# TensorE's order in a pipelined attention: scores behind the projection, and the values products of two units side by side

## The chip, the cores and the metric

The kernel runs on one core of a Trainium2 chip. The metric is the device time of one execution in microseconds (us), lower is better; the time given is the median of three runs.

## The reference

One encoder layer for 512 tokens of width 1024: a mixer of two groups of eight attention heads, a LayerNorm, a mixture of 32 experts of which each token uses two, and a second LayerNorm. The part that the change touches is the mixer:

```python
def hybrid_mixer(x, w_in, w_out, rel_bias):
    proj = x @ w_in
    qa, ka, va, qc, kc, vc = jnp.split(proj, cuts, axis=-1)
    ya = stick_breaking_attention(heads(qa), heads(ka), heads(va))
    yc = chunked_rel_attention(heads(qc), heads(kc), heads(vc), rel_bias)
    return jnp.concatenate([merge(ya), merge(yc)], axis=-1) @ w_out
```

The stick-breaking heads weigh a key by sigmoid(z) times the product of sigmoid(-z) over the keys between it and the query (a scan over the keys). The other heads use a softmax with a relative-position bias.

## The kernel before

Five engines run their own instruction lists and meet on semaphores. TensorE runs its list strictly in the order written by hand in `block.tensor`.

**Attention.** Heads are taken two at a time: `PAIRS` = 8 pairs, the first four stick-breaking, the last four softmax. A pair has four units (`UNITS`), one for each block of 128 queries, the longest first: a unit with o = 0 has 512 keys, o = 1 has 384, o = 2 has 256, o = 3 has 128. There are `ALL` = 32 units u, and `parts(u)` gives pair i, place o, block b and kind. `DELAY` = 2. For each unit TensorE does four things:

- `scores(u)` (L1235): query by key products, two matmuls into one pair of PSUM banks `SC`. It waits until unit u-1's scores have been read out of that pair (`s_z`).
- `turn(u)` (L1248): transposes the finished weights `Z` into `TR`, 2(b+1) transposes. It waits for the finished weights (`s_p`) and until the last turned weights were copied out of `TR` (`s_wT`).
- `combine(u)` (L1261): the values products, 2(b+1) matmuls of the turned weights `wT` with `values`, into `YT`. It waits for `wT` (`s_wT`).
- `project_step` (L1224): a part of the projection of the next pair's keys (steps 0 to 7) and queries (steps 8 to 15), three matmuls a step, `STEPS` = 4 steps a unit, so 12 matmuls of 128x512. Each half waits for its weight chunk, split into a high and a low part (`s_lo`).

In the last pair there is nothing more to project, and `early_out` (L1294) takes the projection's place in the first two units: six matmuls each of the output projection. The second one waits for weight chunk 25 (`s_lo`).

**The other engines, for a stick-breaking unit.** ScalarE (L619 on) copies the turned weights of unit u-2 to `wT`, then computes sigmoid(-z) into `fail` (L635) and sigmoid(z) into `Z` (L639) from the scores, then, at o = 0 and o = 2, the high part of a weight chunk (L586). GpSimd (L484 on) masks the diagonal block of `fail` and of `Z` (L489), then, at o = 0 and o = 2, computes the low part of that chunk (L478). VectorE (L787 on) scans `fail` (L794) and multiplies `Z` by it (L799), which sets `s_p`. At o = 1 it also copies the next keys out of PSUM (L783); at o = 2 it also splits the pair before into high and low parts (`pair_out`, L830), for which it waits for all of that pair's values products (`s_pv`).

**For a softmax unit.** VectorE adds the bias (L807), takes the maximum (L814) and negates it, ScalarE does the exponentials (L647), VectorE the reciprocal and the scaling (L827), which sets `s_p`. VectorE ends one unit before it begins the next. ScalarE's high part at o = 0 stands behind the exponentials of that unit; GpSimd's low part follows it.

**After the attention** the output projection, the first LayerNorm, the router and the experts follow; the expert weights arrive by DMA on SP's queue, in a ring of seven experts. SP waits for the last values product (`s_pv`, L390) before it asks for the last four output chunks and for experts 0 to 3.

Of the kernel before, what the change touches and what calls it, by code (L numbers as in the profile page):

```python
# [32 lines left out]
def build(nc, x, w_in, w_out, rel_bias, ln1_g, ln1_b, w_group, b_group, w_expert, b_expert,  # L33
# [41 lines left out]
    with ExitStack() as ctx:  # L75
# [234 lines left out]
        ALL = PAIRS * UNITS  # L310
        FIRST_SOFT = PAIRS_SB * UNITS
        DELAY = 2
# [3 lines left out]
        def parts(u):  # L316

            i, o = u // UNITS, u % UNITS
            return i, o, ORDER[o], STICK if i < PAIRS_SB else SOFT
# [865 lines left out]
        def _(pe):  # L1185
# [38 lines left out]
            def project_step(i, step):  # L1224

                if step < KD:
                    if step == 0 and i > 0:
                        pe.wait_ge(s_k, i)
                    project(PK, FIRST_QK + 2 * i, 0, slice(step, step + 1), s_pk)
                else:  # L1230
                    if step == KD and i > 0:
                        pe.wait_ge(s_q, i)
                    project(PQ, FIRST_QK + 1 + 2 * i, 1, slice(step - KD, step - KD + 1), s_pq)

            def scores(u):  # L1235
                i, o, b, kind = parts(u)
                if o == 0:
                    pe.wait_ge(s_q, i + 1)
                    pe.wait_ge(s_k, i + 1)
                if u >= 1:  # L1240
                    pe.wait_ge(s_z, u)
                for h in range(2):
                    own = slice(h * DH, (h + 1) * DH)
                    mm = nc.tensor.matmul(SC[:, h, 0:W[b]], q_f[own, i % 2, b * P:(b + 1) * P],
                                          k_f[own, i % 2, 0:W[b]], start=True, stop=True)
                mm.then_inc(s_sc, 1)

            def turn(u):  # L1248

                i, o, b, kind = parts(u)  # L1250
                pe.wait_ge(s_p, u + 1)
                if u >= 1:
                    pe.wait_ge(s_wT, u)
                first = S - W[b] if kind == STICK else 0
                for h in range(2):
                    for j in range(b + 1):
                        mm = nc.tensor.transpose(TR[h][:, j * P:(j + 1) * P],  # L1257
                                                 Z[:, u % 2, h, first + j * P:first + (j + 1) * P], ident[:, :])
                mm.then_inc(s_tr, 1)

            def combine(u):  # L1261

                i, o, b, kind = parts(u)
                pe.wait_ge(s_wT, u + 1)
                if o == 0 and i >= 2:
                    pe.wait_ge(s_yTl, i - 1)
                for j in range(b + 1):
                    for h in range(2):
                        own = slice(h * DH, (h + 1) * DH)
                        mm = nc.tensor.matmul(YT[i % 2][own, b * P:(b + 1) * P],  # L1270
                                              values[:, j, i * P + h * DH:i * P + (h + 1) * DH],
                                              wT[:, u % 2, h, j * P:(j + 1) * P], start=(j == 0), stop=(j == b))
                mm.then_inc(s_pv, 1)
# [20 lines left out]
            def early_out(c):  # L1294
                pe.wait_ge(s_lo, FIRST_OUT + c + 1)
                if c == 0:
                    pe.wait_ge(s_q, PAIRS)
                    pe.wait_ge(s_k, PAIRS)
                out_products(EARLY_TILE, c)

            for u in range(ALL):
                i, o, b, kind = parts(u)
                if u >= DELAY:
                    turn(u - DELAY)
                scores(u)
                if i + 1 < PAIRS:
                    for step in range(STEPS * o, STEPS * (o + 1)):
                        project_step(i + 1, step)
                elif o < EARLY_CHUNKS:
                    early_out(o)  # L1310
                if u >= DELAY:
                    combine(u - DELAY)
            for u in range(ALL - DELAY, ALL):
                turn(u)
                combine(u)
# [219 lines left out]
```

## Time and profile before

| what | value |
|---|---|
| median of 3 runs | 609.51 us (609.0 to 616.18) |
| span of the profiled execution | 613.3 us |
| mean granted TensorE clock | 0.936 of full speed |
| TensorE matmuls busy | 511.7 us (83%) |
| VectorE, ScalarE, GpSimd busy | 266.6, 159.2, 150.5 us |
| the attention's units on TensorE | from 73.6 to 241.2 us |

The profiled execution is 3.8 us above the median and within the three runs. A busy share is an average over stages: in the attention TensorE stands nearly always at work, in the last third the expert weights' DMA does.

### The profile page before, as it was taken

The numbers are of one execution on the slowest core, as the hardware profiler recorded it, in microseconds if no ns is written. First come the engines' busy times: TensorE is split into PE (matmuls) and PEld (weight loads), VectorE is DVE, ScalarE is ACT, GpSimd is POOL, SyncE is SP. The second block draws the span as 40 slices with busy tenths as digits, with TensorE's granted clock in tenths as the row PEclk, the third lists the DMA queues.
The fourth block names the chain that finished last, engine by engine and source line by source line (L and its number), as shares of the span: only waits on it lengthen the run. The fifth ranks groups of instructions, "written<-read, shape, count | busy, mean of one in ns | idle before, by whom it ended". The sixth has DMA issues, their size and how long they took to land.

```text
span 613.3 us, 7932 instructions
## 1 busy us (share of the span) xinstructions
PE 511.7 (83%) x3060; PEld 341.6 (56%) x3060; DVE 266.6 (43%) x434; ACT 159.2 (26%) x312; POOL 150.5 (25%) x129
## 2 busy tenths in 40 slices
PE   4999999999999977998528996788888887878692
PEld 4887776677667745886425553455444444544340
DVE  3300187779566645006522763332333231336167
ACT  4221445454544533225200111111111010111132
POOL 3433445535131310440010231111111111121000
PEclk9999999999999977999757998998888898999897
DMA  6433223932112133589940149999999999999743
GB/s 243 135 103 97 75 69 131 262 101 69 34 36 69 45 137 128 201 302 405 386 168 26 39 132 418 416 415 418 417 415 417 416 415 416 417 417 418 290 161 137
DMA packets 53239, 144.12 MB, mean 235 GB/s; under 512 B 11014, under 2 KB 27414, under 8 KB 45008
## 3 DMA queue, kind: packets, MB, share of 16 engines
q1 hardware_dynamic: 48160, 134.40, 57.0%
q0 software_dynamic: 5040, 9.18, 4.4%
q8 instruction: 26, 0.43, 0.3%
q14 instruction: 13, 0.11, 0.1%
HBM read 135.45 MB, written 16.27 MB: 247 GB/s over the span
## 4 chain that ended last, share of the span: by engine, by line
PE 39%; issue 8%; DMA 7%; DVE 6%; ACT 1%; SPq 0%; DVEq 0%; POOLq 0%
PE bank L1400 17%; PE bank L1427 8%; DMA gate_w<-in_w_gate 6%; PE bank L1388 2%; PE bank L1196 2%; PE bank L1198 2%; PE bank L1197 2%; PE bank L1402 2%; DMA xe<-h_rows,idx_all 1%; PE bank L1344 1%; PE bank L1413 1%; DVE hx L1158 1%; DVE xeT L1010 0%; DVE xeT L1014 0%; DVE hx L867 0%
## 5 line engine op out<-in xcount | busy, mean ns | idle before, releaser
L1400 PE MATMUL bank<-gate_w,xeT 128*64 128x256 f32 x512 | 133.1, 419 | 44.9 <-issue 42.1
L1402 PE MATMUL bank<-up_w,xeT 128*64 128x256 f32 x512 | 133.6, 420 | 0.0
L1400 PEld LDWEIGHTS bank<-gate_w,xeT 128*64 128x64 f32 x512 | 75.0, 152 | 82.4 <-issue 56.7
L478 POOL TENSOR_TENSOR w_lo<-raw,w_hi 128x1024 fp32r<-128x1024 f32 x32 | 80.6, 2520 | 131.4 <-ACT w_hi L586 131.4
L1402 PEld LDWEIGHTS bank<-up_w,xeT 128*64 128x64 f32 x512 | 74.9, 152 | 0.0
L1023 DVE TENSOR_TENSOR silu_hid<-silu_hid,bank 64x256 f32<-64x256 f32 x32 | 13.5, 423 | 136.4 <-ACT silu_hid L709 136.4
L1427 PE MATMUL bank<-down_w,hidT 128*64 128x512 f32 x256 | 61.4, 599 | 1.8 <-issue 1.8
L709 ACT ACTIVATE silu_hid<-bank 64x256 f32<-64x256 f32 x32 | 12.0, 376 | 186.1 <-PE bank L1402 186.1
L1196 PE MATMUL bank<-xT_hi,w_hi 128*128 128x512 f32 x128 | 53.6, 418 | 0.8 <-ACT values L605 0.8
L1198 PE MATMUL bank<-xT_lo,w_hi 128*128 128x512 f32 x128 | 50.7, 396 | 0.0
L1197 PE MATMUL bank<-xT_hi,w_lo 128*128 128x512 f32 x128 | 50.5, 395 | 0.0
L586 ACT ACTIVATE w_hi<-raw 128x1024 fp32r<-128x1024 f32 x32 | 33.8, 1057 | 62.7 <-PE bank L1198 47.8
L516 POOL DMA_INDIRECT xe<-h_rows,idx_all x16 | 16.9, 1058 | 100.8 <-PE bank L1388 89.5
L794 DVE TENSOR_TENSOR_SCAN fail<-fail 128x512 f32<-128x512 f32 (+3 forms) x32 | 27.0, 883 | 24.1 <-POOL fail L489 23.8
L719 ACT ACTIVATE y_rows<-bank 64x512 f32<-64x512 f32 x32 | 18.9, 591 | 67.0 <-PE bank L1427 64.4
L1196 PEld LDWEIGHTS bank<-xT_hi,w_hi 128*128 128x128 f32 x128 | 24.0, 188 | 17.9 <-issue 11.4
L526 POOL DMA_INDIRECT expert_rows<-y_rows,idx_all x15 | 14.7, 982 | 78.2 <-DVE y_rows L1041 73.8
L626 ACT ACTIVATE wT<-bank 128x512 f32<-128x512 f32 (+3 forms) x64 | 24.3, 432 | 36.2 <-PE bank L1257 35.8
L1041 DVE COPY y_rows<-bank 64x512 f32<-64x512 f32 x32 | 22.2, 694 | 20.6 <-PE bank L1427 20.2
L1427 PEld LDWEIGHTS bank<-down_w,hidT 128*64 128x64 f32 x256 | 17.5, 136 | 23.6 <-issue 20.1
L1196 PE MATMUL bank<-w_hi,yT_hi 128*128 128x512 f32 x64 | 26.4, 413 | 4.3 <-POOL w_lo L478 4.3
L1270 PE MATMUL bank<-wT,values 128*64 128x128 f32 x320 | 25.5, 290 | 4.2 <-ACT wT L626 4.2
(165 smaller groups left out, 795.4 us busy)
## 6 DMA issues: line engine op xcount, KB each, us to landing
gate_w<-in_w_gate SPq DMA_DIRECT2D x32, 1024.0 KB, 24.9
up_w<-in_w_up SPq DMA_DIRECT2D x32, 1024.0 KB, 24.6
down_w<-in_w_down SPq DMA_DIRECT2D x32, 1024.0 KB, 24.1
raw<-in_w_in SPq DMA_DIRECT2D x24, 512.0 KB, 3.9
expert_rows<-xe SPq DMA_DIRECT2D x1, 4096.0 KB, 15.1
raw<-in_w_out SPq DMA_DIRECT2D x8, 512.0 KB, 3.4
hx<-in_x SPq DMA_DIRECT2D x4, 512.0 KB, 5.2
h_rows<-hx SPq DMA_DIRECT2D x4, 512.0 KB, 11.4
```

Of the source, the lines that this page charges most:

```text
L478: nc.gpsimd.tensor_tensor(w_lo[:, slot, :], raw[:, slot, :], w_hi[:, slot, :].bitcast(F32), ALU.subtract).then_inc(s_lo, 1)
L586: nc.scalar.activation(w_hi[:, slot, :], raw[:, slot, :], ACT.Copy).then_inc(s_hi, 1)
L626: ins = nc.scalar.activation(wT[:, u % 2, h, 0:W[b]], TR[h][:, 0:W[b]], ACT.Copy)
L794: ins = nc.vector.tensor_tensor_scan(f, f, f, 1.0, ALU.mult, ALU.min)
L1041: nc.vector.tensor_copy(y_rows[half(h), D // 2:], DN[h][1]).then_inc(s_yd, 1)
L1196: nc.tensor.matmul(dst, a_hi, b_hi, start=start, stop=False)
L1197: nc.tensor.matmul(dst, a_lo, b_hi, start=False, stop=False)
L1198: return nc.tensor.matmul(dst, a_hi, b_lo, start=False, stop=stop)
L1270: mm = nc.tensor.matmul(YT[i % 2][own, b * P:(b + 1) * P], values[:, j, i * P + h * DH:i * P + (h + 1) * DH], wT[:, u % 2, h, j * P:(j + 1 ...
L1400: nc.tensor.matmul(GATE[h], xeT[:, m % 2, c, half(h)], gate_w[r][:, c, :], start=(c == 0), stop=(c == KD - 1))
L1402: mm = nc.tensor.matmul(UP[h], xeT[:, m % 2, c, half(h)], up_w[r][:, c, :], start=(c == 0), stop=(c == KD - 1))
L1427: mm = nc.tensor.matmul(DN[q][j], hidT[:, q, b, :], down_w[r][:, b, j * 512:(j + 1) * 512], start=(b == 0), stop=(b == FB - 1))
```

## The change

Inside the loop over the units the projection (or the early output products) now comes before the scores, and the values products come behind the scores, for two units at once, behind every second unit. Nothing else differs: the same instructions, waits, buffers and delays.

```diff
                 if u >= DELAY:
                     turn(u - DELAY)
-                scores(u)
                 if i + 1 < PAIRS:
                     for step in range(STEPS * o, STEPS * (o + 1)):
                         project_step(i + 1, step)
                 elif o < EARLY_CHUNKS:
                     early_out(o)
-                if u >= DELAY:
+                scores(u)
+                if u % 2 == 0 and u >= DELAY:
+                    if u > DELAY:
+                        combine(u - DELAY - 1)
                     combine(u - DELAY)
+            combine(ALL - DELAY - 1)
             for u in range(ALL - DELAY, ALL):
                 turn(u)
                 combine(u)
```

So unit u, u even, ends with the values products of units u-3 and u-2; unit u, u odd, ends with its scores.

## Rows read from the trace of the kernel before

**Rows 1.** Busy time by engine in one stick-breaking and one softmax pair
```profile
core 0: us, PE busy (x) PEld busy (x) DVE busy (x) ACT busy (x) POOL busy (x), PEclk, DMA share, GB/s
94.00:114.50 20.50, 20.50 (x126) 14.13 (x125) 15.81 (x15) 10.54 (x20) 10.73 (x10) 1.00 0.63 231
176.00:196.50 20.50, 20.50 (x126) 14.13 (x125) 12.84 (x28) 10.23 (x27) 4.80 (x2) 1.00 0.17 52
```
**Rows 2.** The chain that ended last, in time: start us, us, what
```profile
240.51 0.69 PE bank L1270 x4
...
309.53 7.48 DMA xe<-h_rows,idx_all
```
**Rows 3.** Timeline of TensorE in the second pair: start us, us, instruction, count
```profile
92.57 1.13 PE L1244 MATMUL bank<-k_f,q_f 64*128 64x512 f32 x4
93.63 0.50 PE L1196 MATMUL bank<-xT_hi,w_hi 128*128 128x512 f32 x1
...
96.63 0.66 PE L1270 MATMUL bank<-wT,values 128*64 128x128 f32 x8
97.22 0.44 PE L1257 MATMUL bank<-ident,Z 128*128 128x128 f32 x2
97.58 0.92 PE L1244 MATMUL bank<-k_f,q_f 64*128 64x384 f32 x4
98.43 0.50 PE L1196 MATMUL bank<-xT_hi,w_hi 128*128 128x512 f32 x1
...
101.43 0.44 PE L1270 MATMUL bank<-wT,values 128*64 128x128 f32 x4
101.80 1.09 PE L1257 MATMUL bank<-ident,Z 128*128 128x128 f32 x8
102.82 0.70 PE L1244 MATMUL bank<-k_f,q_f 64*128 64x256 f32 x4
```
**Rows 4.** Timelines of GpSimd and VectorE, units 0 and 1 of pairs
```profile
96.77 3.28 POOL L478 TENSOR_TENSOR w_lo<-raw,w_hi 128x1024 fp32r<-128x1024 f32 x1
...
79.67 1.34 DVE L799 TENSOR_TENSOR Z<-Z,fail 128x1024 f32<-128x1024 f32 x1
...
97.90 3.23 DVE L799 TENSOR_TENSOR Z<-Z,fail 128x1024 f32<-128x1024 f32 x1
...
103.45 0.96 DVE L799 TENSOR_TENSOR Z<-Z,fail 128x768 f32<-128x768 f32 x1
```
**Rows 5.** Timelines of GpSimd and VectorE, unit 2 of the second pair
```profile
106.02 2.73 POOL L478 TENSOR_TENSOR w_lo<-raw,w_hi 128x1024 fp32r<-128x1024 f32 x1 [0.55 <-ACT w_hi L586]
...
106.63 2.67 DVE L799 TENSOR_TENSOR Z<-Z,fail 128x512 f32<-128x512 f32 x1
```
**Rows 6.** Timeline of VectorE, unit 0 of a softmax pair
```profile
175.75 1.23 DVE L807 TENSOR_TENSOR Z<-bank,bias 128x1024 f32<-128x1024 f32 x1 [2.14 <-PE bank L1244]
...
180.23 0.88 DVE L827 TENSOR_SCALAR Z<-Z,pinv 128x512 f32<-128x512 f32 x2
```
**Rows 7.** Timeline of TensorE, first scores and last pair, with idle before
```profile
73.55 1.13 PE L1244 MATMUL bank<-k_f,q_f 64*128 64x512 f32 x4 [0.89 <-ACT q_f L613]
...
215.57 1.13 PE L1244 MATMUL bank<-k_f,q_f 64*128 64x512 f32 x4
...
224.41 0.80 PE L1196 MATMUL bank<-w_hi,yT_hi 128*128 128x512 f32 x1 [4.32 <-POOL w_lo L478]
...
227.27 0.69 PE L1270 MATMUL bank<-wT,values 128*64 128x128 f32 x4
...
238.23 1.12 PE L1270 MATMUL bank<-wT,values 128*64 128x128 f32 x8 [2.40 <-ACT wT L626]
```
**Rows 8.** Timeline of VectorE, units 29 and 30 in the last pair
```profile
222.02 0.95 DVE L807 TENSOR_TENSOR Z<-bank,bias 128x768 f32<-128x768 f32 x1
...
225.96 0.75 DVE L827 TENSOR_SCALAR Z<-Z,pinv 128x384 f32<-128x384 f32 x2
230.82 0.69 DVE L807 TENSOR_TENSOR Z<-bank,bias 128x512 f32<-128x512 f32 x1 [4.12 <-PE bank L1244]
```
**Rows 9.** Busy time and granted clock (PEclk) behind two idle stretches
```profile
225.00:228.00 3.00, 3.00 (x11) 1.74 (x10) 0.91 (x3) 0.72 (x4) 0.00 (x0) 0.50 0.90 306
396.00:400.00 4.00, 1.15 (x12) 0.86 (x13) 0.94 (x2) 0.54 (x1) 0.90 (x1) 1.00 1.03 418
```

## The prediction

> **What bounds the kernel now.** I read three views. First the table of busy time by stretch: in a stick-breaking pair and in a softmax pair alike TensorE is busy 20.50 of 20.50 us at full clock, while no other engine passes 15.81 [rows 1]. So the attention's seven pairs with a projection are bound by TensorE's list itself, and everything the other engines do for a unit is hidden behind the two units that stand between its scores and its turn. Second, the timelines, to see how much of that cover is left over, because the change shortens it. Third, the chain that ended last: it starts with the attention's last values product at 240.51 and runs through the gather of token rows at 309.53 (a DMA that needs the router's result) to the end [rows 2]. Expert weights are asked for when slots of the ring come free, and that clock too starts with the attention's end. I therefore carry a shift of the attention's end to the end of the kernel one to one.
>
> **What TensorE's pieces cost.** I take starts, because the matmuls' ends overlap. Scores of 512 keys: 93.63 - 92.57 = 1.06 us; of 384: 98.43 - 97.58 = 0.85; so 0.21 less for each 128 keys: 0.63 and 0.42. Projection, 12 matmuls: 96.63 - 93.63 = 3.00. Values products: 97.22 - 96.63 = 0.59 for 8, 101.80 - 101.43 = 0.37 for 4, so 0.055 each and 0.15 for the change of kind; 0.81 for 12, 1.03 for 16. Turn: 0.36 for 2, 102.82 - 101.80 = 1.02 for 8, so 0.11 each; 0.58 and 0.80 for 4 and 6 [rows 3]. A pair sums to 2.96 + 12.0 + 2.80 + 2.76 = 20.5, which is the 20.50 of [rows 1]: no waits are in it.
>
> **What the edit removes.** Two units' values products side by side save one change of kind, 0.15 us, for every two units: 0.3 a pair, about 2 us in all if TensorE never waits. The new neighbours (turn before projection, scores before turn, scores before values) do not occur in the trace. Every change of kind there costs 0.14 to 0.21 by the fits above; I take the same for the new ones, with 0 and 0.3 as ends. On the path that remains this is about 2 us either way. No DMA is moved: the pieces are matmuls and semaphore waits only. SP's waits (for the last query projection and for the last values product) keep their order and come later or earlier with TensorE.
>
> **What the edit takes away: cover.** Before, two projections, two values products, one turn and one scores lie between the end of scores(u) and turn(u). After, it is one projection, one turn, one scores and one double values product. I walk one pair, with t = 0 at the end of the scores of its 512-key unit.
>
> Unit 0. Scores ended at 93.63, and the product that completes the weights at 97.90 + 3.23 = 101.13: 7.50 us. That product would take 1.34 (79.67, the first pair); here it stands still until GpSimd's low part, 96.77 + 3.28 = 100.05, is over, and ends 1.08 later [rows 4]. All of this hangs on the scores, so it shifts with them and 7.50 stays. TensorE now arrives at turn(0) after values 1.26 (0.81 + 0.59 less 0.14), turn(3) of the pair before 0.36, projection 3.00, scores 0.85: 5.47. It waits about 2.1 us, to 7.57. Behind it on TensorE's list stand the projection, the next scores and the values products, and behind these all other engines, so nothing covers the wait.
>
> The Trainium skill, "SBUF — State Buffer", section "Who interferes with whom", says of VectorE and GpSimd that an instruction that starts first keeps the shared port and the other fully blocks. By that rule a product that starts before the low part would pay nothing, which is the second rival below; the rows show the low part first.
>
> Unit 1. Its product ended at 103.45 + 0.96 = 104.41, 10.78 after unit 0's scores [rows 4]; turn(1) comes at about 7.57 + 1.02 + 3.00 + 0.63 + 1.26 = 13.5. No wait.
>
> Unit 2. Scores end at 102.82 + 0.63 = 103.45 [rows 3], the product at 106.63 + 2.67 = 109.30, again held by a low part (106.02 + 2.73) [rows 5]: 5.85. About 0.33 of it was ScalarE still copying turned weights, which now lies earlier; 5.5 remain. TensorE arrives after 1.26 + 0.80 + 3.00 + 0.42 = 5.48: a wait of 0.1 (0.45 if the 0.33 stay).
>
> The pair: turn(0) at 7.57, scores(2) end at 7.57 + 1.02 + 3.00 + 0.63 = 12.22, turn(2) at 17.8, next pair's t = 0 at 17.8 + 0.58 + 3.00 + 1.06 = 22.45. Against 20.50 that is 1.95 more.
>
> Softmax pairs. Unit 0's weights are done at 180.23 + 0.88 = 181.11, and its scores ended 0.12 before 175.75, so 5.48 [rows 6]; TensorE arrives at 5.47. A tie: waits of some 0.25 in a pair eat the 0.3 that is saved. I take -0.05 a pair.
>
> **The sum.** Start: now TensorE idles 0.89 until the query copy and ends the first scores at 73.55 + 1.06 = 74.61 [rows 7]; after, the projection fills that idle time and the first t = 0 is at 76.46. No values products precede, and the low part of that time is done early, so unit 0 needs only 5.4: turn(0) at 81.9, scores(2) end at 86.6, turn(2) at 92.1, the second pair's t = 0 at 96.75, against 93.63: +3.1. Three stick-breaking periods: 3 x 1.95 = +5.9. Three softmax periods: -0.15. In the last of them only six early output matmuls stand ahead of the scores (half of 2.8, and 0.19), not the 3.00 of a projection: -1.4. So the last pair's t = 0 is 7.4 later than its 215.57 + 1.06 = 216.63 [rows 7].
>
> Last pair. The second early output part waits for its chunk until 224.41, t + 7.78, and ends at 227.27, t + 10.64, at half clock (0.50) [rows 7, 9]. Before, scores(29) were sent ahead of it, and VectorE worked on unit 29 under the wait; now they come behind it, at t + 12.15 with 1.5 for scores at half clock. VectorE needs 226.71 - 222.02 = 4.7 for unit 29 and starts unit 30 at t + 17.0, where it was at 230.82, t + 14.2 [rows 8]. From there the order of work is the same: +2.8.
>
> Total 3.1 + 5.9 - 0.15 - 1.4 + 2.8 = +10.2 us. Against the profiled execution 613.3 + 10.2 = 623.5; it ran 3.8 above the median, and against the median 609.5 + 10.2 = 619.7, 1.7% slower.
>
> **The rivals.**
>
> Clock falls in each stall: slower still. The granted clock fell to 0.50, the 1.2 GHz level, after an idle stretch of 4.32 [rows 7, 9], and the 8 values products behind 2.40 idle took 1.12 where 0.66 is usual [rows 3, 7]. Against it: behind 2.85 idle in the experts' stage the clock stayed 1.00 [rows 9], and the new stall is 2.1 us behind dense work. If it falls, at least the 2.86 us from 224.41 to 227.27 go at half speed, 1.4 lost; at most all of the turn, projection and scores behind the stall, whose matmuls take 4.1 at full speed, so 4.1 lost. Four times this is 6 to 16; the middle gives +11, so 631. The Trainium skill, "TensorE: Matmul & The Clock Gate", Part 1, states that idle time returns the array to the lower of its two levels, which is this rival. I give it 0.17.
>
> No stall (not slower). The place is turn(0) of each stick-breaking pair. If the product starts before GpSimd's low part it is not held, the weights are ready at about 5.4, TensorE arrives at 5.47 and nothing waits; the point from which it decides is the low part starting later than the scan's end. Then the start is +1.1, six periods give -0.3 each, the last pair -1.4 and +2.8: +0.7, so 610.2. Against it: the high part is queued right behind the sigmoids and nothing in the edit delays it. 0.13.
>
> Gains without losses: no stall, and the last pair's chain hidden as well: -2, so 607.5. The wait at 224.41 speaks against it, since the scores behind it cannot start. 0.04, and 0.04 for worse stalls than any of these.
>
> **How the numbers follow.** My forecast has 0.62, with a range of its own from 616 to 624 (the 2 us of the changes of kind, 0.35 a pair at turn(2), 1 us of the last pair). To leave no more than 2 in 10 outside, the range takes in most of the no-stall case and a clock that falls in some stalls: 611 to 630. About 2% (12.2 us) is what a measurement of this kernel can tell from no change. The forecast lies 2 us below that bound, so a third of its weight is beyond it: slower 0.40, with the clock's case. Faster by 2% would need over half of all changes of kind to vanish: 0.03. Same: 0.57.
>
> **What the profile would show.** Right: TensorE idle about 2 us ahead of L1257 x8 once in each stick-breaking pair, released by VectorE L799; a period of 22.4 there and 20.4 to 20.5 in softmax pairs; 6 us idle ahead of the second early output part; the attention ending near 251.4. Wrong: no idle ahead of L1257; L799 of 1.3 instead of 3.2; half clock inside the pairs; or an end of the kernel that does not shift with the attention's.

## The result and the profile after

The changed kernel took 629.2 us (median of 5 runs, 624.1 to 630.3) against 609.3 us: 1.032 times the kernel before, 95% interval 1.029 to 1.035, or +20.0 us. The forecast was slower, 619.7 us, with a range from 611 to 630. Direction and range held; the size was half of what came. The range held narrowly, 0.8 us from its upper end, and the prediction had given its largest chance, 0.57, to a change of less than 2%; slower by more had 0.40. Executions of one kernel differ here by several microseconds, with the clock that TensorE is granted in its stalls and in the router, so below the two profiles are compared stage by stage, and each kernel has a second profiled execution.

Busy time in four stretches of the changed kernel (columns as in [rows 1]: the engines' busy time, then the granted clock, DMA share and GB/s; of the scores and values products the trace lists two matmuls for each one in the kernel): a stick-breaking pair with half clock in it, one without, a softmax pair, and the last pair.

```profile
95.90:119.40 23.50, 21.07 (x127) 15.16 (x125) 15.80 (x15) 10.42 (x19) 10.70 (x10) 0.93 0.69 235
...
142.90:164.95 22.05, 19.60 (x127) 14.06 (x125) 15.82 (x15) 11.81 (x20) 10.71 (x10) 1.00 0.17 48
...
186.90:208.80 21.90, 19.93 (x127) 14.10 (x126) 12.67 (x27) 9.77 (x27) 4.72 (x2) 1.00 0.15 49
...
230.80:256.90 26.10, 15.61 (x107) 10.50 (x105) 11.75 (x26) 8.88 (x27) 2.34 (x1) 0.80 0.35 141
```

Where [rows 1] had 20.50 busy of 20.50, TensorE now idles about 2.4 us in every stick-breaking pair and 2.0 in every softmax pair. Its timeline in two stick-breaking pairs, the first with half clock behind the stall, the second without:

```profile
100.27 0.92 PE L1244 MATMUL bank<-k_f,q_f 64*128 64x384 f32 x4
103.36 1.09 PE L1257 MATMUL bank<-ident,Z 128*128 128x128 f32 x8 [2.17 <-DVE Z L799]
104.20 0.66 PE L1196 MATMUL bank<-xT_hi,w_hi 128*128 128x512 f32 x1
104.66 0.63 PE L1197 MATMUL bank<-xT_hi,w_lo 128*128 128x512 f32 x1
...
108.72 0.70 PE L1244 MATMUL bank<-k_f,q_f 64*128 64x256 f32 x4
...
114.95 0.66 PE L1257 MATMUL bank<-ident,Z 128*128 128x128 f32 x4 [0.25 <-DVE Z L799]
115.36 0.47 PE L1196 MATMUL bank<-xT_hi,w_hi 128*128 128x512 f32 x1
...
150.45 1.09 PE L1257 MATMUL bank<-ident,Z 128*128 128x128 f32 x8 [2.18 <-DVE Z L799]
154.28 0.70 PE L1244 MATMUL bank<-k_f,q_f 64*128 64x256 f32 x4
```

The stall stands ahead of the 512-key unit's turn, 2.17 us, released by VectorE's product: the place, the releaser and the size that the prediction named. From that turn to the next scores it is 5.36 us in the first of the two pairs and 3.83 in the second: matmuls of 0.63 instead of 0.40 mark the half clock, which costs 1.5 us; the granted clock was 0.50 from 105 to 107 us. GpSimd's low part and the product that waits for it, in the first of these pairs:

```profile
98.97 3.25 POOL L478 TENSOR_TENSOR w_lo<-raw,w_hi 128x1024 fp32r<-128x1024 f32 x1
...
100.10 3.20 DVE L799 TENSOR_TENSOR Z<-Z,fail 128x1024 f32<-128x1024 f32 x1
```

They are the 3.28 and 3.23 of [rows 4], only later. In a softmax pair (its 512-key scores end at 186.88) VectorE, GpSimd and TensorE show three waits that the prediction did not have:

```profile
191.47 0.88 DVE L827 TENSOR_SCALAR Z<-Z,pinv 128x512 f32<-128x512 f32 x2
...
192.26 2.35 POOL L478 TENSOR_TENSOR w_lo<-raw,w_hi 128x1024 fp32r<-128x1024 f32 x1 [9.55 <-ACT w_hi L586]
...
192.65 1.06 PE L1257 MATMUL bank<-ident,Z 128*128 128x128 f32 x8 [0.44 <-ACT wT L626]
...
194.76 0.47 PE L1196 MATMUL bank<-xT_hi,w_hi 128*128 128x512 f32 x1 [1.04 <-POOL w_lo L478]
...
204.77 0.47 PE L1196 MATMUL bank<-xT_hi,w_hi 128*128 128x512 f32 x1 [0.49 <-POOL w_lo L478]
```

The weights of the 512-key unit are done at 192.35, 5.47 after the scores, as the prediction read. The projection waits for the low part of its own chunk, 1.04 and 0.49, and the turn for ScalarE's copy of the turned weights before, 0.44. In the last pair, TensorE and VectorE:

```profile
228.24 0.47 PE L1196 MATMUL bank<-w_hi,yT_hi 128*128 128x512 f32 x1 [2.04 <-issue]
...
229.77 1.13 PE L1244 MATMUL bank<-k_f,q_f 64*128 64x512 f32 x4
...
238.60 0.80 PE L1196 MATMUL bank<-w_hi,yT_hi 128*128 128x512 f32 x1 [6.09 <-POOL w_lo L478]
...
241.46 1.65 PE L1244 MATMUL bank<-k_f,q_f 64*128 64x384 f32 x4
...
243.15 0.96 DVE L807 TENSOR_TENSOR Z<-bank,bias 128x768 f32<-128x768 f32 x1 [6.85 <-PE bank L1244]
...
256.49 0.44 PE L1270 MATMUL bank<-wT,values 128*64 128x128 f32 x4 [0.54 <-ACT wT L626]
```

The wait ahead of the second early output part grew from 4.32 [rows 7] to 6.09, and VectorE now idles 6.85 through it. The attention ends at 256.93, where it ended at 241.20.

### The profile page after: what moved, and what is told of

Its sections match the earlier page's. It is cut to its first block, busy times and chain, and to the rows that moved or that the text cites. A ratio compares the mean times of both kernels' runs of the same rounds, so it can differ in the third digit from the quotient of the medians.

```text
span 622.3 us, 7932 instructions
## 1 busy us (share of the span) xinstructions
PE 506.0 (81%) x3060; PEld 341.1 (55%) x3060; DVE 265.5 (43%) x434; ACT 157.4 (25%) x312; POOL 150.7 (24%) x129
## 4 chain that ended last, share of the span: by engine, by line
PE 38%; issue 7%; DMA 7%; DVE 6%; ACT 1%; SPq 0%; DVEq 0%; POOLq 0%
PE bank L1403 16%; PE bank L1430 8%; DMA gate_w<-in_w_gate 6%; PE bank L1391 2%; PE bank L1196 2%; PE bank L1198 2%; PE bank L1197 2%; PE bank L1405 2%; DMA xe<-h_rows,idx_all 1%; PE bank L1347 1%; PE bank L1416 1%; DVE hx L1158 1%; DVE xeT L1010 0%; DVE xeT L1014 0%; DVE hx L867 0%
## 5 line engine op out<-in xcount | busy, mean ns | idle before, releaser
L1403 PE MATMUL bank<-gate_w,xeT 128*64 128x256 f32 x512 | 131.0, 414 | 41.7 <-issue 39.0
L1405 PE MATMUL bank<-up_w,xeT 128*64 128x256 f32 x512 | 131.5, 415 | 0.0
L1197 PE MATMUL bank<-xT_hi,w_lo 128*128 128x512 f32 x128 | 51.8, 405 | 0.0
L1257 PE MATMUL bank<-ident,Z 128*128 128x128 f32 x160 | 25.6, 294 | 10.8 <-DVE Z L799 9.5
L1041 DVE COPY y_rows<-bank 64x512 f32<-64x512 f32 x32 | 22.2, 694 | 21.9 <-PE bank L1430 18.1
L647 ACT ACTIVATE Z<-Z,nnear 128x512 f32<-128x512 f32 (+3 forms) x32 | 17.7, 555 | 52.9 <-DVE nnear L816 52.9
L1430 PEld LDWEIGHTS bank<-down_w,hidT 128*64 128x64 f32 x256 | 17.5, 136 | 23.6 <-issue 20.1
```

The lines of the kernel that those rows point to most:

```text
L1041: nc.vector.tensor_copy(y_rows[half(h), D // 2:], DN[h][1]).then_inc(s_yd, 1)
L1197: nc.tensor.matmul(dst, a_lo, b_hi, start=False, stop=False)
L1257: mm = nc.tensor.transpose(TR[h][:, j * P:(j + 1) * P], Z[:, u % 2, h, first + j * P:first + (j + 1) * P], ident[:, :])
L1403: nc.tensor.matmul(GATE[h], xeT[:, m % 2, c, half(h)], gate_w[r][:, c, :], start=(c == 0), stop=(c == KD - 1))
L1405: mm = nc.tensor.matmul(UP[h], xeT[:, m % 2, c, half(h)], up_w[r][:, c, :], start=(c == 0), stop=(c == KD - 1))
L1430: mm = nc.tensor.matmul(DN[q][j], hidT[:, q, b, :], down_w[r][:, b, j * 512:(j + 1) * 512], start=(b == 0), stop=(b == FB - 1))
```

## The experiments

**The same two kernels again.**

> The changed kernel once more, for a second profiled execution. In the first, the clock fell behind two of the three 2.17 us stalls (1.5 us each), and the stage from the last values product to the end took 365.4 us, with the router at full clock. If the half clock depends on the moment and not on the kernel, the stalls stay 2.17 to 2.18, the number of them with half clock behind them is 0 to 3, each such pair is 23.5 us long and each other one 22.0; attention ends between 255 and 258.5; the later stage differs by up to 8 us from the first execution. If the clock depends on the kernel alone, all of these repeat within 0.3 us.

> The kernel before once more, for a second profiled execution. The attention has no idle stretch of over 1 us before the last pair, so its periods repeat at 20.50 and it ends at 241 within 1 us. The stage behind it was 372.1 us in the first; if its length is a matter of the moment, it lies anywhere from 364 to 374.

Measured: 630.1 us for the changed kernel (ratio 1.030, 1.019 to 1.041), and 1.003 (0.996 to 1.010) for the kernel before against itself. The profiled executions had spans of 628.2 and 605.7 us; the attention ended at 261.04 and 238.54, and what follows took 367.16 us in both. So between these two all of the 22.5 us lies in the attention. Two expectations missed: the kernel before ended its attention 2.5 us earlier than 241, with its last pair 23.65 us long instead of 25.63, and the changed kernel later than 258.5. The stalls repeat; the clock behind them does not repeat exactly. Timeline of TensorE in the second execution of the changed kernel, second pair:

```profile
100.52 0.92 PE L1244 MATMUL bank<-k_f,q_f 64*128 64x384 f32 x4
103.61 1.97 PE L1257 MATMUL bank<-ident,Z 128*128 128x128 f32 x8 [2.18 <-DVE Z L799]
105.23 0.78 PE L1196 MATMUL bank<-xT_hi,w_hi 128*128 128x512 f32 x1
...
230.00 0.77 PE L1196 MATMUL bank<-w_hi,yT_hi 128*128 128x512 f32 x1 [2.04 <-issue]
```

Here the turn itself runs at half clock, and so does the early output part behind the 2.04 us; the clock fell behind all three 2.18 us stalls (periods 23.44, 23.61 and 23.58 us), in the first execution behind two of three. Distances from one pair's 512-key scores to the next give the bill, second executions, with the terms of the prediction's sum:

| stretch | before | after | difference | predicted |
|---|---|---|---|---|
| kernel's start to the second pair's scores | 91.90 | 95.04 | +3.1 | +3.1 |
| three stick-breaking periods | 61.5 | 70.6 | +9.1 | +5.9 |
| two softmax periods | 41.0 | 43.8 | +2.8 | -0.1 |
| softmax period into the last pair | 20.5 | 23.3 | +2.8 | -1.5 |
| last pair's scores to the attention's end | 23.7 | 28.2 | +4.6 | +2.8 |
| sum | | | +22.5 | +10.2 |

Between the first two executions the same differences were +2.2, +7.6, +2.8, +1.5 and +1.5, in all +15.7.

**Each half of the change alone.** The first keeps the values products behind every unit, the second keeps the scores ahead of the projection; both diffs are against the changed kernel.

```diff
                 scores(u)
-                if u % 2 == 0 and u >= DELAY:
-                    if u > DELAY:
-                        combine(u - DELAY - 1)
+                if u >= DELAY:
                     combine(u - DELAY)
-            combine(ALL - DELAY - 1)
```

> Only the scores are moved behind the projection; the values products follow every unit as before. Theory (lost cover): the stall ahead of turn of the 512-key unit stays, 2.4 us in each stick-breaking pair (arrival 0.59 + 0.36 + 3.00 + 0.85 + 0.37 = 5.2 after the scores, weights ready at 7.5), the softmax pairs stay near 22 us, and the attention ends 14 to 17 us later than the 241.2 of the kernel before; time about 3% above before. Rival (the pairing of the values products is what costs, because wT and YT come free late): attention ends near 241 and the time is that of before within 0.5%.

Measured: ratio 1.040 (1.031 to 1.049). The stall ahead of the same turn is 2.47 us, three times of three with half clock behind it (this profiled execution, 644.6 us, was the slowest of four):

```profile
104.26 1.97 PE L1257 MATMUL bank<-ident,Z 128*128 128x128 f32 x8 [2.47 <-DVE Z L799]
105.88 0.78 PE L1196 MATMUL bank<-xT_hi,w_hi 128*128 128x512 f32 x1
```

Stick-breaking periods are 23.6 to 23.8 us, softmax periods 21.9, and the attention ends at 262.2, later than the 255 to 258 expected. The scores' new place alone costs as much as the whole change, and perhaps a little more.

```diff
                     turn(u - DELAY)
+                scores(u)
                 if i + 1 < PAIRS:
...
                     early_out(o)
-                scores(u)
                 if u % 2 == 0 and u >= DELAY:
```

> Only the values products of two units are put side by side; scores stay ahead of the projection. Theory (lost cover comes from the scores alone): two projections still lie between scores and turn, arrival about 8.5 us against 7.5, no stall, TensorE stays 20.2 to 20.5 us a pair; the saved changes of kind give 0 to -2 us, time within 0.5% of before. Rival (pairing costs): stalls ahead of the values products or turns of 1 us or more a pair, time 1 to 2% above before.

Measured: 605.5 us, ratio 0.9935 (0.9912 to 0.9957), 0.7% faster than the kernel before. Busy time in a stick-breaking and a softmax pair:

```profile
91.60:111.80 20.20, 19.95 (x126) 14.29 (x126) 15.78 (x15) 10.40 (x20) 10.55 (x10) 1.00 0.57 215
172.50:192.70 20.20, 19.95 (x126) 14.30 (x126) 12.71 (x27) 10.10 (x28) 4.79 (x2) 1.00 0.20 59
```

and on TensorE's timeline, at the start of the third pair:

```profile
111.78 1.13 PE L1244 MATMUL bank<-k_f,q_f 64*128 64x512 f32 x4 [0.25 <-ACT q_f L613]
```

Periods fell from 20.50 to 20.22, 0.28 a pair, and no turn waits. That this is near the 0.3 of two saved changes of kind is partly luck: TensorE works only 19.95 us, 0.55 less than before, and the 512-key scores now wait 0.25 for the copy of their queries, because no values products stand between the projection and them any more. The pairing is a gain, just above the 0.5% expected, and the change's loss hides it.

**GpSimd's low part in two halves,** in the changed kernel.

```diff
                 pool.wait_ge(s_hi, n + 1)
-                nc.gpsimd.tensor_tensor(w_lo[:, slot, :], raw[:, slot, :], w_hi[:, slot, :].bitcast(F32),
-                                        ALU.subtract).then_inc(s_lo, 1)
+                for j in range(2):
+                    n_ = slice(j * D // 2, (j + 1) * D // 2)
+                    ins = nc.gpsimd.tensor_tensor(w_lo[:, slot, n_], raw[:, slot, n_], w_hi[:, slot, n_].bitcast(F32),
+                                                  ALU.subtract)
+                ins.then_inc(s_lo, 1)
```

> The changed kernel, with each of GpSimd's low parts computed by two instructions of 512 columns instead of one of 1024. Theory (VectorE's product stands still until the GpSimd instruction that started first is over): the product of the 512-key unit gets in behind the first half, weights are ready at about 6.1 us after the scores instead of 7.5, the stall ahead of that turn falls from 2.17 to 0.6 to 1.0 in pairs 1 to 3 and stays 1.75 in pair 0, where the low part came earlier; no half clock behind it; attention 4 to 8 us shorter than in the changed kernel. Rival (the product itself takes 3.2 us, whatever GpSimd does): the stall stays 2.2 and the time is that of the changed kernel.

Measured, GpSimd's two halves, VectorE's product and TensorE's turn in the second pair (this kernel's lines lie 2 or 3 further down):

```profile
100.84 4.38 POOL L480 TENSOR_TENSOR w_lo<-raw,w_hi 128x512 fp32r<-128x512 f32 x2
...
101.98 2.11 DVE L802 TENSOR_TENSOR Z<-Z,fail 128x1024 f32<-128x1024 f32 x1
...
104.15 1.09 PE L1260 MATMUL bank<-ident,Z 128*128 128x128 f32 x8 [1.10 <-DVE Z L802]
```

The first half ends at 103.0, the product 1.1 us later, and the second half at 105.2. The product takes 2.11 instead of 3.20, 1.09 less, and the stall falls by as much (1.07 to 1.08) in pairs 1 to 3; behind none of the three did the clock fall, and their periods are 21.00 us instead of 22.0 and 23.5. So the product is held by the GpSimd instruction in progress. 1.10 is just above the 0.6 to 1.0 expected. The attention ended at 255.9, against 256.9 and 261.0, because the clock fell in its first pair (1.75 us of stall, period 21.43) and in its last, and because the two halves together take longer (in the softmax pairs 2.50 us for 2.35, with periods of 22.2 for 21.9). The four runs took 620.7 to 640.1 us, too far apart to compare. So the expected gain of 4 to 8 us in the attention did not come as a whole; it is seen in the three stick-breaking periods alone, 63.0 us against 69.1 and 70.6.

**The chunks split one unit earlier,** in the changed kernel: ScalarE's high part and GpSimd's low part of the keys' chunk behind o = 1, of the queries' chunk behind o = 3 of the pair before.

```diff
-                if o == 0 and i >= 1:
-                    low_part(FIRST_QK + 3 + 2 * i, 1)
-                if o == 2 and i + 1 < PAIRS:
+                if o == UNITS - 1 and i + 1 < PAIRS:
+                    low_part(FIRST_QK + 5 + 2 * i, 1)
+                if o == 1 and i + 1 < PAIRS:
                     low_part(FIRST_QK + 4 + 2 * i, 0)
...
-                if o == 0 and i >= 1:
-                    high_part(FIRST_QK + 3 + 2 * i, 1, FIRST_QK // 2 + 1 + i, (s_pq, i + 1))
-                if o == 2 and i + 1 < PAIRS:
+                if o == 1 and i + 1 < PAIRS:
                     high_part(FIRST_QK + 4 + 2 * i, 0, FIRST_QK // 2 + 2 + i, (s_pk, i + 2))
                 if o == UNITS - 1 and i + 1 < PAIRS:
                     q_out(i + 1)
+                    high_part(FIRST_QK + 5 + 2 * i, 1, FIRST_QK // 2 + 2 + i, (s_pq, i + 2))
```

> The changed kernel, with the splits of the weight chunks (ScalarE's high part, GpSimd's low part) one unit earlier: keys' chunk behind unit o=1 instead of o=2, queries' chunk behind o=3 instead of o=0 of the next pair. Theory: no low part stands in the way of the 512-key unit's product, so its weights are ready at about 5.5 and the 2.2 us stalls go to about 0; the waits for low parts in the softmax pairs (1.04 and 0.49 a pair) and the 6.1 us ahead of the second early output part go; the attention is 18 to 24 us shorter than in the changed kernel, time 603 to 612. Rival (TensorE's own order costs the time through cover that is too short for any chain): stalls of 1.5 us or more stay ahead of the turns and the time stays above 618.

Measured: ratio 0.995 (0.9916 to 0.9985) to the kernel before. VectorE's product and TensorE's turn in the second pair (lines lie one further up):

```profile
100.04 1.22 DVE L798 TENSOR_TENSOR Z<-Z,fail 128x1024 f32<-128x1024 f32 x1
...
101.32 1.09 PE L1256 MATMUL bank<-ident,Z 128*128 128x128 f32 x8 [0.21 <-DVE Z L798]
...
104.55 2.94 DVE L798 TENSOR_TENSOR Z<-Z,fail 128x768 f32<-128x768 f32 x1
...
107.55 0.88 PE L1256 MATMUL bank<-ident,Z 128*128 128x128 f32 x6 [0.45 <-DVE Z L798]
```

With no low part under it the product takes 1.22, and the stall is 0.21; the product of the next unit is held instead (2.94 for 0.96), which costs 0.45. Stick-breaking periods are 20.23 to 20.25 us and softmax periods 20.3, the 6.09 us wait is gone, and the attention ends at 239.8, 17 to 21 us earlier than in the changed kernel. So most of the cost comes from where the chunks' splits stand, and not from TensorE's new order by itself. Not all of it: the kernel before with the same earlier splits (below) ends its attention at 236.4, so with the splits out of the way the new order still costs 3.4 us, where it cost 15.7 and 22.5.

**The early output parts behind the scores again,** in the changed kernel.

```diff
-                elif o < EARLY_CHUNKS:
-                    early_out(o)
                 scores(u)
+                if i + 1 == PAIRS and o < EARLY_CHUNKS:
+                    early_out(o)
```

> The changed kernel, with the early output parts of the last pair back behind that unit's scores, as in the kernel before; the projection stays ahead of the scores. Theory: the 2.04 us of the first early output part (it waits for ScalarE's copy of the last queries) shrinks by the scores that now stand ahead, the scores of unit 29 go out ahead of the 6.1 us wait for the weight chunk and VectorE works under it; first scores of the last pair 207 to 212 to last values product about 24 us after the last pair's scores instead of 26 to 28; attention 4 to 7 us shorter than in the changed kernel (from 257 to 261 to 251 to 255), and stick-breaking and softmax periods unchanged. Rival (the last pair's place in the order costs nothing, only the waits ahead of it): attention ends at 256 or later.

Measured: ratio 1.023 (1.013 to 1.033). Timeline of TensorE in the last pair:

```profile
227.16 1.13 PE L1244 MATMUL bank<-k_f,q_f 64*128 64x512 f32 x4 [1.99 <-ACT q_f L613]
...
231.41 0.92 PE L1244 MATMUL bank<-k_f,q_f 64*128 64x384 f32 x4
...
236.00 0.50 PE L1196 MATMUL bank<-w_hi,yT_hi 128*128 128x512 f32 x1 [3.68 <-POOL w_lo L478]
```

From that pair's scores to the attention's end it is 24.0 us, as expected, and the attention ends at 251.19. The 2 us ahead of it stayed (1.99): they wait for ScalarE's copy of the last queries, and the scores need it as much as the early output part; that part of the expectation was wrong, and so was its "207 to 212" for that pair's first scores, which came at 227.16. Of its three 2.17 us stalls one had half clock behind it (periods 22.00, 22.00, 23.56).

**A better version.** The values products paired, the scores ahead of the projection, and the splits one unit earlier; and, to see the last by itself, the kernel before with the earlier splits alone (edits as above).

> Scores stay ahead of the projection, the values products stand side by side behind every second unit, and the splits of the weight chunks are done one unit earlier. Theory: the 3.7 us wait ahead of the second early output part of the paired kernel goes, and half clock behind it; the attention ends at 231 to 234 and the time is 599 to 604, below the kernel before and below the paired kernel (605.5). Rival: the earlier low part of the queries' chunk now stands ahead of the 512-key unit's mask on GpSimd and turns get stalls of over 0.5 us a pair; then the time is 605 or more.

> The kernel before, with the splits of the weight chunks one unit earlier and nothing else. Theory: the periods stay 20.50, the 4.32 us wait ahead of the second early output part goes, the attention ends at 234.5 to 237.5, time 603 to 606. Rival: the wait only moves to the scores or turns of the last pair, attention ends above 240.

> The kernel with scores ahead of the projection, values products paired and the splits one unit earlier, again with more rounds. If the shorter attention (234.2 against 238.5 to 241.2) reaches the end, runs without half clock in the router are at 600 to 603, about 1% below the kernel before. Rival: what the attention gains is given back behind it, time 606 or more in the fastest runs too.

Measured: ratios 0.984 (0.973 to 0.994) and, with more runs, 0.989 (0.985 to 0.993) for the first, some 1% faster than the kernel before, with the fastest run of all kernels here (600.1 us); its attention ended at 234.2 and 234.3. The intervals meet that of the pairing alone (0.991 to 0.996), so that the earlier splits add to it is not shown. The second measured 1.003 (0.999 to 1.007), where 603 to 606 us had been expected. In it the attention did end earlier, at 236.4 against 238.5 and 241.2, but the time did not follow. The stretch with the router, in that kernel and in the second execution of the kernel before:

```profile
279.00:303.00 24.00, 21.31 (x103) 20.50 (x101) 8.84 (x20) 9.16 (x16) 0.16 (x1) 0.58 0.99 380
```

```profile
282.00:296.00 14.00, 11.61 (x98) 11.15 (x98) 7.34 (x17) 6.94 (x14) 0.54 (x1) 1.00 1.01 384
```

The granted clock was 0.58 instead of 1.00 there, and the stage behind the attention took 376.5 instead of 367.2 us: 8.3 of the difference stand in the router, 1.2 in the output projection ahead of it. All four profiled executions with earlier splits show a low clock in the router, of the other eight only that of the kernel with the scores moved alone; fastest runs of 600.1 and 604.2 us with earlier splits suggest that it is not always so. The low clock goes with the output projection just before: from the attention's end that took 43.0 to 43.7 us in these five executions and 41.0 to 42.9 in the other seven. Why the clock is low there is open.

## Why the prediction was right in direction and half in size

**Right.** One to one: the stage after the attention took 367.16 us in both second executions, with the same clock in it (0.91), so every microsecond of the attention reached the end. This is shown for these two alone: in the first executions that stage took 372.1 us before and 365.4 after; 5.4 of this difference stand behind the router, and why is open. The start: +3.1 predicted, +3.1 and +2.2 measured. The main mechanism: the lost cover and the 2.1 us stall at turn(0) came as 2.17, and the wait at turn(2) as 0.25 (0.1 to 0.45). The product's hold is shown from both sides: 3.20 with the low part whole, 2.11 with it in halves, 1.22 without. The Trainium skill, "SBUF — State Buffer", section "Who interferes with whom", has an exclusive port that the instruction that started first keeps. These three durations agree.

Of the signs that the prediction named for being wrong, one came, half clock inside the pairs; and of those for being right, softmax periods of 20.4 to 20.5 (21.9 came) and the attention's end near 251.4 (256.9 and 261.0) did not. That the range still held is partly luck: the second measurement, 630.1, lies just outside it.

**The softmax pairs, -0.1 forecast and +2.8 measured in two: the step "A tie" failed.** It looked at the weights of unit 0 alone (they were on time). It did not ask when the projection's own chunk is ready, though the stick-breaking walk had the end of such a low part in view: in a softmax pair the high part stands behind the exponentials and the low part ends at 192.26 + 2.35 = 194.61, 7.7 us after the scores; TensorE now comes to that projection at 6.8 (194.76 - 1.04 = 193.72). It lost 1.04 + 0.49 + 0.44 a pair and won back about 0.5.

**The clock, named as a rival with 0.17 and all or nothing: it came in part.** Counting the stalls ahead of the 512-key unit's turn in all kernels' profiles, it fell behind 6 of 9 of 2.17 to 2.18 us, 3 of 3 of 2.47, 0 of 3 of 1.10, and 1 of 6 of 1.75 (the first pair's). Each fall cost 1.5 us (23.5 against 22.0), at the rival's lower price of 1.4. That is where the stick-breaking pairs went from +5.9 to +9.1: three falls are 4.5, less 3 x 0.45, because the period without a fall is 22.0 and not 22.45. The step that failed is the reading of [rows 9], where 2.85 us of idling in the kernel before left the clock at 1.00, as a sign that 2.1 us would too:

```profile
399.03 0.40 PE L1400 MATMUL bank<-gate_w,xeT 128*64 128x256 f32 x1 [2.85 <-issue]
```

The rows held both outcomes (1.12 where 0.66 is usual, behind 2.40 idle [rows 7]), and a chance for each stall would have been the right form. The Trainium skill, "TensorE: Matmul & The Clock Gate", Part 1, has idle time return the array to the lower of two levels. The trace agrees in the level: 0.50 from 105 to 107 us, behind the first 2.17 us stall.

**The changes of kind, 0.14 to 0.21 assumed for all.** The turn before the projection costs almost none: 115.36 - 114.95 = 0.41 for 4 transposes against 0.58 ahead of the scores. 0.17 saved four times is 0.7 a pair, which the sum did not have. In a stick-breaking pair at full clock 0.45 of it stayed (22.0 for 22.45); the waits took the rest.

**The last pair.** The 6.1 us wait for the chunk and VectorE idle behind it were foreseen. Not foreseen was the first early output part's own wait of 2.04 for the queries' copy, which needs the unit before to be through its exponentials: -1.5 became +1.5 in the first execution's period into the last pair, with another 1.5 of a softmax period's new waits, and +2.8 in the second execution's, with half clock behind the 2.04. From the last pair's scores to the end 4.6 were measured for 2.8 in the one execution and 27.16 - 25.63 = 1.5 in the other, where the order is the same and the clock differs; that 2.8 lies between is luck.

## What to carry to other kernels

When a producer is moved later in an in-order engine's list, list every wait of the pieces that now come sooner, not only the chain of the piece that was moved: here the projection's own chunk was as late as the scores' consumers. A change made of two moves can hide a gain in a loss: pairing alone was worth 0.7%, and fixing who is late (the splits) undid most of the other half's cost. A stall in a full TensorE can cost more than its length: 1.5 us more behind six of the nine stalls of 2.17 us here. Price half clock behind it per stall, with a chance.

## What the runs showed of the hardware that was not expected

Half clock behind stalls as short as 2.17 us in an otherwise full TensorE, and once behind 1.75, though 2.85 idle had left it alone in the experts' stage [rows 9]. And a VectorE instruction held by GpSimd got in between two GpSimd instructions that stand back to back: with the low part in two halves the product took 2.11 us instead of 3.20, without any other edit.
